# Attention of layer two: the order in which the units of its two maps are paired

## The edit

```diff
-                units = [x for two in zip(units[:4 * NT], units[4 * NT:]) for x in two]
+                units = [x for h in range(4) for n in range(NT) for x in (units[NT * h + n], units[NT * (4 + h) + NT - 1 - n])]
```

## What the kernel has to compute

```python
def fox_attention(q, k, v, log_f):            # 8 heads of 64
    s = einsum('bqhd,bkhd->bhqk', qb, k) * scale
    s = s + (cb[..., :, None] - c[..., None, :])          # c = cumsum(log_f)
    s = where(qpos >= kpos, s, -inf)
    p = softmax(s); return einsum('bhqk,bkhd->bqhd', p, v)

def diff_attention(q1, q2, k1, k2, v, lam):   # 4 heads, values 128 wide
    p1 = softmax(where(mask, q1 k1 * scale, -inf))
    p2 = softmax(where(mask, q2 k2 * scale, -inf))
    p = p1 - lam * p2
    return einsum('bhqk,bkhd->bqhd', p, v)
```

## Where the time went without the edit

| | us |
|---|---|
| median of three runs | 2338.84 (2334.21 to 2342.34) |
| the profiled execution: its time | 2336.04 |
| the profiled execution: its span in the trace | 2334.2 |

### Its profile

How to read it: one execution, slowest core, us unless ns; L and a number is a source line. 1 busy time by engine, 2 the same in 40 slices (tenths; PEclk the granted TensorE clock), 3 DMA queues, 4 the chain that set the end, 5 groups by cost and what they waited for, 6 DMA issues and landing times. The chain is left out here.

```text
span 2334.2 us, 35182 instructions
## 1 busy us (share of the span) xinstructions
PE 2190.0 (94%) x13241; PEld 1757.2 (75%) x13241; DVE 1218.5 (52%) x1873; ACT 834.7 (36%) x1322; POOL 988.2 (42%) x515
## 2 busy tenths in 40 slices
PE   6995998799999999899888999999999899999998
PEld 4673986688888888777657888888776558888887
DVE  3336534777814772332663577731298633777601
ACT  3443222433313332332353333332233554333322
POOL 5230211344443444366562444444465514444442
PEclk8997999899999999899899999999999999999999
DMA  4220001233332333233101333333332003333332
GB/s 133 55 68 20 4 26 38 81 90 90 108 100 81 100 98 104 81 82 82 46 1 55 91 90 101 96 89 98 92 97 73 1 10 99 90 90 99 88 101 90
DMA packets 347228, 177.23 MB, mean 76 GB/s; under 512 B 20851, under 2 KB 344302, under 8 KB 347118
## 3 DMA queue, kind: packets, MB, share of 16 engines
q1 hardware_dynamic: 346620, 175.60, 26.1%
q10 hardware_dynamic: 210, 0.08, 0.0%
q0 software_dynamic: 288, 0.03, 0.0%
HBM read 173.57 MB, written 2.11 MB: 75 GB/s over the span
## 5 line engine op out<-in xcount | busy, mean ns | idle before, releaser
L313 POOL TENSOR_TENSOR wlo<-raw,whi 128x1024 fp32r<-128x1024 f32 (+3 forms) x347 | 795.1, 2295 | 1069.6 <-ACT whi L847 570.1
L326 PE MATMUL banks<-xhi,whi 128*128 128x512 f32 x1680 | 664.8, 396 | 5.7 <-DVE cb L1033 3.2
L328 PE MATMUL banks<-xhi,wlo 128*128 128x512 f32 x1680 | 655.2, 390 | 0.0
L327 PE MATMUL banks<-xlo,whi 128*128 128x512 f32 x1680 | 654.9, 390 | 0.0
L326 PEld LDWEIGHTS banks<-xhi,whi 128*128 128x128 f32 x1680 | 316.1, 188 | 81.6 <-issue 11.6
L327 PEld LDWEIGHTS banks<-xlo,whi 128*128 128x128 f32 x1680 | 316.2, 188 | 67.5 <-issue 3.4
L328 PEld LDWEIGHTS banks<-xhi,wlo 128*128 128x128 f32 x1680 | 316.0, 188 | 66.8
L955 ACT ACTIVATE cb<-banks,conv 128x512 f32<-128x512 f32 x152 | 117.8, 778 | 444.1 <-DVE banks L1022 444.1
L847 ACT ACTIVATE whi<-raw 128x1024 fp32r<-128x1024 f32 (+1 forms) x205 | 200.4, 987 | 136.4 <-DMA raw<-in_ffn_w_out_dram 61.4
L326 PE MATMUL banks<-ghi,whi 128*128 128x512 f32 x608 | 236.6, 389 | 0.3 <-DVE glo L1043 0.3
L327 PE MATMUL banks<-glo,whi 128*128 128x512 f32 x608 | 236.5, 389 | 0.0
(11 more groups left out here) (460 smaller groups left out, 2606.6 us busy)
## 6 DMA issues: line engine op xcount, KB each, us to landing
raw<-in_ffn_w_in_dram SPq DMA_DIRECT2D x88, 512.0 KB, 3.8
raw<-in_w_ffn_up_dram SPq DMA_DIRECT2D x64, 512.0 KB, 4.0
raw<-in_w_ffn_down_dram SPq DMA_DIRECT2D x32, 512.0 KB, 3.6
raw<-in_ev_w_in_dram SPq DMA_DIRECT2D x25, 512.0 KB, 3.9
raw<-in_ffn_w_out_dram SPq DMA_DIRECT2D x32, 384.0 KB, 3.5
raw<-in_ffn_w_out_dram SPq DMA_DIRECT2D x32, 320.0 KB, 3.2
raw<-in_od_w_in_dram SPq DMA_DIRECT2D x20, 512.0 KB, 3.6
raw<-in_w_in_dram SPq DMA_DIRECT2D x16, 512.0 KB, 3.7
```

The lines of the kernel that those rows point to most:

```text
L313: return pool.tensor_tensor(wlo[c][:, 0:n, :], raw[b][:, 0:n, :], whi[c][:, 0:n, :].bitcast(F32), ALU.subtract)
L326: pe.matmul(acc, whi[b][:, k, :], hi(k), start=first and k == 0, stop=False)
L327: pe.matmul(acc, whi[b][:, k, :], lo(k), start=False, stop=False)
L328: mm = pe.matmul(acc, wlo[b][:, k, :], hi(k), start=False, stop=last and k == n - 1)
```

## A guess before measuring

Bound by latency, a ring of engines waiting for each other, none full. Three cycles +3.4, head +2.4, tail -2.4 sum to +3.4 us, from the median of three runs, 2338.84, to 2342; range 2333 to 2349.

## On the chip

Change in run time: +0.3%.

| | before | after |
|---|---|---|
| median of 14 runs each, us | 2336.69 (2333.14 to 2342.34) | 2341.97 (2339.56 to 2346.93) |
| ratio of the times | | 1.003, interval 1.0022 to 1.0039 |
| the profiled execution: time, span | 2336.04, 2334.2 | 2341.37, 2339.6 |

The kernel is slower by 0.3%, which by the interval is 5 to 9 us; the medians lie 5.3 apart. "Slower by over 0.3%", to which the prediction gave 0.10, is neither shown nor ruled out by that interval. The time forecast, 2342.0, was met to the tenth by luck: its sum held +3.4 us, and its base, the median of three runs, lay 2.2 above the median of fourteen.

The account below looks back on a forecast made before the run.

Parts of the forecast that it names:

- The ring: Engines waiting on each other in layer two's attention: score, reduce, exponentials, then ScalarE's copy; claimed to bind a 20.08 us cycle.
- legs C and D: Steady cycle, from reduce of the three-block forgetting unit to next cycle's first score: 4.82 to 5.80 and 4.67 to 5.00 us.
- Legs A and B: Steady cycle, from its first score to reduce of the three-block forgetting unit: 4.58 to 4.53 and 6.01 to 5.87 us.
- The head: Start of the attention stage, up to the first score of the four-block forgetting unit: +2.4 us, bounds 0 and 3.3.
- The tail: End of the attention stage, behind the last score of the four-block forgetting unit: -2.4 us, range -3 to -1.8.
- The stage behind: What follows the attention stage: costed at nothing, unless its matmuls met another clock.
- The clock rival: TensorE's clock drops each cycle at a 1.9 us wait, four-block forgetting with one-block differential unit: 2352 us, chance 0.06.
- Balance of the work within a step: Rival: attention pairs of 640 columns each close the gaps, 15 us less, 2324 us; chance 0.06.

## Looking back

### Why the prediction was right, and where it was not

- **The ring, legs C and D**: right in mechanism and size, 5.80 and 5.00. Its terms were differences of rows at their own width (copies and weightings of D1 and D4), so what was common fell out.
- **Legs A and B**: right in what comes after what, over-summed by 0.21 and 0.26. The stretch from score F1 to the weighting of F3, put at 0.94, took 0.79. And where one row follows another without a wait, the sum added lengths; the distance from start to start is less, since a row's length runs past the start of the next. The weighting of F4 is 1.09 long and the next score starts 1.02 after it; F3's 0.88 and 0.80; the join of D4 0.73 and 0.65, costed at 0.78; the copy of F1 0.42 and 0.33. Hence a cycle longer by 0.65 instead of 1.12, in the lower half of the range given (0.2 to 1.8).
- **The head**: +3.1 against +2.4, under the bound of 3.3 in the first pair of traces; the second pair of the same two kernels has +4.0 (10.82 to 14.81), over it. Score and reduces of D4 were put at 2.1 and cost 1.51, at the higher clock of this head; its copy and weighting were put at 0.31 and cost 1.59. The heavier weighting stood only in the upper bound; it belonged in the sum, as it does in leg C, and at the lower clock.
- **The tail**: -2.48 against -2.4, right in both terms: the copy of F4 comes 8.82 after its score instead of 10.31, and 3.43 instead of 4.42 follow it.
- **The step that failed**: "The stage behind starts with the same tiles and no DMA waits on this one, so I cost it at nothing. It would cost something if its matmuls met another clock." They met the lower clock sooner, in every trace of the new tail without spare matmuls (18.7 to 18.8 us: three with the ring whole, one with it cut) and in none of the old one (15.9 to 16.2: three and one; a fifth, with the four transposes, gave 16.18). This +2.7 is as much as the whole stage's +2.6. The total came out near the forecast because the cycles cost 1.4 less than their term and this stretch 2.7 more: that is luck, and so is the base that lay too high.
- **The clock rival** was looked for in the wrong place, in the pair F4 D1. The clock decided behind the stage; inside the cycles it fell once in one of two executions, in the pair F3 D2, and not in the other.

### What to carry to other kernels

Balance of the work within a step was worth nothing here, where an in-order program closes a ring; look for the instruction that stands behind another unit's work without needing it, and move that first (here a copy of 0.3 to 0.6 us, 1 to 2 us a cycle). When the end of a stage changes, read the clock of the stage that follows before costing it at nothing. And in a timeline, sum starts to starts, not lengths.

### What was not expected of the hardware

- The same 64 small matmuls of `norm` took 5.51 or 7.79 us from the first group's start to the second's, depending on which tail stood ahead of them, with no wait of TensorE over 1.94 us in either; with the new tail's waits of 0.47, 0.96 and 1.28 filled or shortened, 4.97. Why the two tails differ stays open.
- One program met a fall of the clock in its steady cycles in one execution (0.92 over 22 us) and not in another (1.00), with the same waits.
- With the copy moved, the times of the new order scatter more: 2330.42 to 2344.3, where the profiled execution was 2342.05 and its stage began 5.8 us later than that of before (1149.47 against 1143.68); with the spare matmuls 2325.79 to 2338.01. The old order with the copy moved does not (2331.02 to 2336.37). What sets the low ones apart was not traced and stays open.
